# Two-block fp32 transformer kernel: order of gate projections, a mean, a logarithm and output chunks changed

## The diff under test

In each layer of the first block the mean is taken one pair of chunks later and subtracted after the second short convolution. Gate chunks 4 to 7 of branch a go among the rotations and compressed keys, and the output chunks 0 to 3, which followed those, go among the small products: 0 behind the transposed dt, 1 and 2 among the transposes of x, 3 between the first head's decay and the first head. The 16 products with one column for the modulation go just before output chunk 0. VectorE does the logarithm after all rotations instead of before. In the second block the input and forget gates become the third chunk, the chunks behind them are dealt anew, and one gate chunk moves from before the scores to behind the first two. No product is added or dropped.

```diff
-            if n == 5:
+            if n == 6:
                 t.wait_ge(sem["aconv"], at("aconv", 5))
                 accumulate_ones(0, m.ac, "aconv", 0, con("mean")).then_inc(sem["mu"], 1)
...
-        for n in range(8):
+        def project_gate_a(n):
...
+        for n in range(4):
+            project_gate_a(n)
...
         def project_a(n):
             if n == 0:
                 t.wait_ge(sem["gcopy"], at("gcopy", 8))
                 t.wait_ge(sem["anorm"], at("anorm", 8))
+
+                for q in range(2):
+                    for k in range(8):
+                        mm(ps[:, 0, S + 8 * q + k:S + 8 * q + k + 1], m.ada_mixed[q][:, k * P:(k + 1) * P],
+                           con("ones", 1), start=True, stop=True)
             out_product(C_PA + n, ps[:, n, 0:S], m.ac)
...
+                if b == 0 and g == 3:
+                    project_gate_a(4)
+                elif b == 1 and g == 1:
+                    project_gate_a(5)
...
-        project_a(0)
+        project_gate_a(6)
...
-        project_a(1)
+        project_gate_a(7)
...
-        project_a(2)
...
-        project_a(3)
...
-        for n in range(2):
-            for k in range(8):
-                last = mm(ps[:, unit(j), P + 8 * n + k:P + 8 * n + k + 1], m.ada_mixed[n][:, k * P:(k + 1) * P],
-                          con("ones", 1), start=True, stop=True)
         last.then_inc(sem["dtt"], 1)
         j += 1
+        project_a(0)
...
             last.then_inc(sem["xt"], 1)
             j += 1
+            if h % 2 == 1:
+                project_a(1 + h // 2)
...
-        t.wait_ge(sem["outm"], at("outm", 4))
+        t.wait_ge(sem["outm"], at("outm", 3))
...
         decay(0)
         j += 1
+        project_a(3)
         for h in range(16):
...
# VectorE, first block
             conv(m.xc, m.xpad, "xw", "xb", TAPS_B, n, 2, "xconv")
-            if n == 0:
+            if n == 4:
                 centre(1, m.ac, 0, 8)
...
-        v.wait_ge(sem["dtexp"], at("dtexp", 1))
-        log1p(nc, v, m.dtw[:, 1], m.dtw[:, 0], m.dtw[:, 2], m.dtw[:, 3], m.dtw[:, 4])
...
         j += 2
+        v.wait_ge(sem["dtexp"], at("dtexp", 1))
+        log1p(nc, v, m.dtw[:, 1], m.dtw[:, 0], m.dtw[:, 2], m.dtw[:, 3], m.dtw[:, 4])
...
# GpSimd, behind the compressed keys' position terms
+        for n in (6, 7):
+            low(gate_a(n))
...
# TensorE, second block
-        j = pair(E_Q + 2, j)
+        project(E_IF, ps[:, unit(j), 0:S]).then_inc(done, 1)
+        j += 1
+        j = pair(E_IF + 1, j)
...
-        t.wait_ge(sem["copied"], at("copied", 4))
-        j = value_pair(0, j)
+        t.wait_ge(sem["copied"], at("copied", 2))
+        j = pair(E_QM, j)
...
-        j = value_pair(1, j)
+        t.wait_ge(sem["copied"], at("copied", 6))
+        j = pair(E_KM, j)
...
         t.wait_ge(sem["hsd"], at("hsd", 3))
+        j = value_pair(0, j)
+        t.wait_ge(sem["copied"], at("copied", 7))
+        j = value_pair(1, j)
+        t.wait_ge(sem["hsd"], at("hsd", 4))
         j = pair(E_OM, j)
-        t.wait_ge(sem["copied"], at("copied", 9))
-        j = pair(E_OM + 2, j)
         turn_values()
+        for c in range(2):
+            project(E_OM + 2 + c, ps[:, 1, c * S:(c + 1) * S]).then_inc(done, 1)
...
-        t.wait_ge(sem["vtc"], at("vtc", 1))
-        gate_pair(1, 1)
+        t.wait_ge(sem["copied"], at("copied", 11))
+        project(E_GATE + 2, ps[:, 1, 0:S]).then_inc(done, 1)
...
         scores(0)
         scores(1)
+        project(E_GATE + 3, ps[:, 1, S:2 * S]).then_inc(done, 1)
```

More of the change, by code:

```diff
@@ L60 @@
 C_GA = C_VW + 2
-C_CK = C_GA + 8
+C_CK = C_GA + 6
 C_CV = C_CK + 2
-C_PA = C_CV + 2
+C_PA = C_CV + 4
 C_SSM = C_PA + 4
@@ L72 @@
 E_Q = 0
-E_K = 4
-E_V = 5
-E_IF = 6
+E_IF = 2
+E_K = 5
+E_V = 6
 E_QM = 7
@@ L91, in mix1, with gate_a @@
         return i - C_MIX
+    if i < C_PA:
+        return C_CK - C_MIX + [gate_a(n) for n in (6, 7)].index(i)
     if i < C_ATT:
-        return C_CK - C_MIX + [gate_b(n) for n in range(8)].index(i)
-    return C_CK - C_MIX + 8 + [gate_c(n) for n in range(8)].index(i)
+        return FRONT + [gate_b(n) for n in range(8)].index(i)
+    return FRONT + 8 + [gate_c(n) for n in range(8)].index(i)
+def gate_a(n):
+    return C_GA + n + (4 if n >= 6 else 0)
 def gate_b(n):
@@ L110, in out_b @@
     return C_ATT + (2 * n + 3 if n < 6 else n + 8)
-MIX1 = C_CK - C_MIX + 16
-FRONT = C_CK - C_MIX
+FRONT = C_CK - C_MIX + 2
+MIX1 = FRONT + 16
 MIX2 = E_BR
@@ L504, in low_made @@
         def low_made(i):
-            if i < C_CK:
+            if i < C_PA:
                 t.wait_ge(sem["lo_g"], at("lo_g", NF + mix1(i) + 1))
@@ L661, in layer @@
                 t.wait_ge(sem["gcopy"], at("gcopy", n - 1))
-            project(C_GA + n, ps[:, 2 + n % 2, 0:S]).then_inc(done, 1)
+            project(gate_a(n), ps[:, 2 + n % 2, 0:S]).then_inc(done, 1)
+        for n in range(4):
+            project_gate_a(n)
         def out_product(i, out, src):
@@ L1166, in layer, with high_after, keep_gate_a @@
             act(m.vt[:, b], two(ps, b), ACT.Copy)
-        for n in range(NXB):
-            if n % 2 == 0:
-                a.wait_ge(done, done_at(C_GA + n // 2))
-                if n == 0:
[L1171 to L1174, removed]
+        def high_after(i, before):
+            a.wait_ge(landed[stream.slot(l, i)], landed_at(i))
+            a.wait_ge(done, done_at(before))
+            high(i)
+        def keep_gate_a(n):
+            a.wait_ge(done, done_at(gate_a(n)))
+            if n == 0:
+                act(m.gates, ps[:, 2, S:S + P].rearrange("p (a c) -> p a c", a=2)[:, :, 0:48], ACT.Copy)
+            act(m.gate_a[:, n], ps[:, 2 + n % 2, 0:S], ACT.Copy).then_inc(sem["gcopy"], 1)
+        for n in range(NXB):
+            if n % 2 == 0 and n < 12:
+                keep_gate_a(n // 2)
+                if n < 6:
+                    high_after(gate_a(n // 2 + 3), gate_a(n // 2))
+                elif n >= 8:
+                    high_after(gate_a(n // 2 + 2), gate_a(n // 2))
             a.wait_ge(sem["xconv"], at("xconv", n + 1))
@@ L1184, in layer @@
         j += 1
+        keep_gate_a(6)
         a.wait_ge(sem["kc1"], at("kc1", 1))
@@ L1187, in layer @@
         j += 3
+        keep_gate_a(7)
+        a.drain()
         act(m.gate_a[:], m.gate_a[:], ACT.Sigmoid).then_inc(sem["outsg"], 1)
@@ L1194, in layer @@
         for n in range(2):
-            later_high(gate_b(n))
+            high_after(gate_b(n), gate_a(7))
         j += 1
@@ L1212, in square_y @@
                 act(m.sq[:, n], m.yb[:, n], ACT.Square).then_inc(sem["sq"], 1)
[L1214 to L1217, removed]
         decayed(0)
@@ L1615, in layer @@
         j += 2
+        v.wait_ge(sem["dtexp"], at("dtexp", 1))
+        log1p(nc, v, m.dtw[:, 1], m.dtw[:, 0], m.dtw[:, 2], m.dtw[:, 3], m.dtw[:, 4])
+        ts(m.dtw[:, 0], m.dtraw, 0.0, None, ALU.max)
+        v.drain()
+        tt(m.dtw[:, 3], m.dtw[:, 3], m.dtw[:, 0], ALU.add)
+        v.drain()
+        ts(m.dtw[:, 4], m.dtw[:, 3], m.aexp[0:16], -1.0, ALU.mult, ALU.mult).then_inc(sem["dtv"], 1)
         v.drain()
@@ L1650, in first_branch @@
             tt(m.merged[:, n], ps[:, b, 0:S], m.gate_a[:, n], ALU.mult).then_inc(sem["outm"], 1)
+        v.wait_ge(sem["dtt"], at("dtt", 1))
+        nc.vector.tensor_copy(m.dtt, ps[:, bank(j), 0:64]).then_inc(sem["dttc"], 1)
         v.wait_ge(sem["outsg"], at("outsg", 1))
[L1653 to L1659, removed]
+        v.wait_ge(done, done_at(C_PA))
+        tt(m.mod[:, 48:64], ps[:, 0, S:S + 16], par("ada_b", 48, 16), ALU.add)
+        first_branch(0, C_PA, 0)
         v.drain()
@@ L1671, in layer @@
             j += 1
+            if o == 1:
+                first_branch(1 + a, C_PA + 1 + a, 1 + a)
+        low_mix(gate_b(0))
+        low_mix(gate_b(1))
         wide = lambda t, n, k: t.rearrange("p (h d) -> p h d", d=1).to_broadcast([P, n, k])
@@ L1734, in layer @@
         exponent(0)
-        low_mix(gate_b(0))
-        low_mix(gate_b(1))
         for h in range(16):
@@ L1749, in layer @@
             if h == 0:
+                first_branch(3, C_PA + 3, 3)
                 compressed_maxima()
@@ L1989, in layer @@
         j += 1
-        j = pair(E_Q + 2, j)
+        project(E_IF, ps[:, unit(j), 0:S]).then_inc(done, 1)
+        j += 1
+        j = pair(E_IF + 1, j)
+        t.wait_ge(sem["copied"], at("copied", 1))
         project(E_K, ps[:, unit(j), 0:S]).then_inc(done, 1)
         j += 1
-        t.wait_ge(sem["copied"], at("copied", 1))
         project(E_V, ps[:, unit(j), 0:S]).then_inc(done, 1)
         j += 1
[L1996 to L2001, removed]
         def value_pair(q, j):
@@ L2005, in turn_values @@
         def turn_values():
+            t.wait_ge(sem["copied"], at("copied", 9))
             for a in range(2):
-                nc.tensor.transpose(ps[:, 1, a * P:(a + 1) * P], m.va_t[:, a * P:(a + 1) * P], con("ident"))
+                nc.tensor.transpose(ps[:, 0, a * P:(a + 1) * P], m.va_t[:, a * P:(a + 1) * P], con("ident"))
```

(85 more changed lines are left out.)

## What the kernel has to compute

```python
def hybrid_token_mixer(u, w_in, ...):            # first block, per layer, between two SwiGLU FFNs
    proj = u @ w_in                              # a_in, z, xbc, dt, q, k_c, v_c, k_s, v_s, k_w, v_w, gates
    a = silu(layer_norm(causal_dwconv(val * sigmoid(gate), w31), g, b))       # branch a
    dt = softplus(dt + dt_bias)                  # the logarithm; 16 heads of the state-space branch b
    y_b = mamba2_ssd(z, silu(causal_dwconv(xbc, w4)), dt, ...)
    y_c = nsa_attention(rope(q), compress(k_c), compress(v_c), rope(k_s), v_s, rope(k_w), v_w, ...)
    merged = sigmoid(g_a) * (a @ w_a_out) + sigmoid(g_b) * (y_b @ w_b_out) + sigmoid(g_c) * (y_c @ w_c_out)
    return merged @ w_o

def hybrid_layer(x, ...):                        # second block, per layer
    q_a, k_a, v_a, q_m, k_m, v_m, o_m, if_m, gates = split(rmsnorm(x) @ w_in)
    att = sliding_window_attention(partial_rope(rmsnorm(q_a)), partial_rope(rmsnorm(k_a)), v_a)
    log_f = log_sigmoid(f_pre)                   # second logarithm, from if_m; cumulative sums over it
    hm = rmsnorm(mlstm(q_m, k_m, v_m, i_pre, log_f)) * sigmoid(o_m)
    x = x + (sigmoid(g_a) * (att @ w_att) + sigmoid(g_m) * (hm @ w_m)) @ w_out
    return x + relu(rmsnorm(x) @ w_ff1) ** 2 @ w_ff2
```

## Baseline

| | |
|---|---|
| median of 3 runs | 2751.16 us (2743.35 to 2751.27) |
| the profiled execution's own time, its span | 2749.1 us, 2747.4 us |
| TensorE busy, VectorE busy, ScalarE busy, GpSimd busy | 2590.6, 1779.5, 1184.7, 1004.1 us |
| mean granted TensorE clock | 0.977 of full speed |
| chain that ended last | PE 72%, DVE 17%, DVEq 3%, ACT 3% |
| first block, layer 0, 400 to 430 us (mean of branch a) | PE busy 26.80 of 30.00, DVE 28.83 |
| PE's second window-key chunk starts | 433.12 us, after 1.03 us for the low part made at L1862 |
| ScalarE's squares of branch a (L1146), the next high part (L1017) | end 429.64 us, start 429.55 us |
| 479 to 485 us (rotations of the queries on VectorE) | PE busy 3.46 of 6.00 |
| the logarithm of layer 0 (L1927 to L1942) on VectorE | 457.38 to 475.20 us |
| granted clock 515 to 520, 520 to 525, 525 to 530, 530 to 535 us | 0.75, 0.56, 0.78, 0.50 |
| second block, layer 0: 1970 to 1980, 1980 to 1990 us | PE busy 7.53 and 5.93 of 10.00, granted clock 1.00 and 0.66 |
| second block, layer 0: logarithm and sums (L1927 to L2504) on VectorE | 1942.70 to 1971.01 us |

### Profiler output for the unedited kernel

How to read it: one execution, slowest core, us unless ns; L and a number is a source line. 1 busy time by engine, 2 the same in 40 slices (tenths; PEclk the granted TensorE clock), 3 DMA queues, 4 the chain that set the end, 5 groups by cost and what they waited for, 6 DMA issues and landing times.

```text
span 2747.4 us, 50409 instructions
## 1 busy us (share of the span) xinstructions
PE 2590.6 (94%) x19239; PEld 2432.4 (89%) x19244; DVE 1779.5 (65%) x2798; ACT 1184.7 (43%) x1991; POOL 1004.1 (37%) x588
## 2 busy tenths in 40 slices
PE   4999999999999989999999998998898999998999
PEld 3999998788889989989987887998887999887999
DVE  6774799476376585659975754775644676645576
ACT  2444456145254454444542643444542444542444
POOL 2434986100033323368650001432640344640244
PEclk9999999899999999999998999999999999999999
DMA  8775774233477677767542335763533565433564
GB/s 326 259 266 186 260 208 133 79 106 101 131 264 234 184 257 242 240 218 244 148 143 69 100 109 204 265 212 108 147 115 115 154 184 167 146 103 111 149 187 133
DMA packets 131486, 481.27 MB, mean 175 GB/s; under 512 B 14848, under 2 KB 14848, under 8 KB 130560
## 3 DMA queue, kind: packets, MB, share of 16 engines
q1 hardware_dynamic: 107280, 389.12, 46.3%
q0 software_dynamic: 23040, 83.90, 8.5%
q10 hardware_dynamic: 1008, 6.06, 0.6%
HBM read 475.87 MB, written 3.15 MB: 174 GB/s over the span
## 4 chain that ended last, share of the span: by engine, by line
PE 72%; DVE 17%; DVEq 3%; ACT 3%; POOL 2%; issue 2%; DMA 0%; ACTq 0%; SPq 0%; POOLq 0%
PE ps L437 17%; PE ps L439 16%; PE ps L438 16%; DVE ps L1555 5%; PE ps L667 5%; PE ps L2197 2%; PE ps L971 2%; DVEq L1560 2%; PE ps L522 2%; PE ps L2163 1%; POOL ring_parts L1862 1%; DVE ps L1515 1%; PE ps L470 1%; PE ps L891 1%; PE ps L902 1%
## 5 line engine op out<-in xcount | busy, mean ns | idle before, releaser
L438 PE MATMUL ps<-u_parts,high 128*128 128x256 f32 x3840 | 1092.3, 284 | 0.0
L438 PEld LDWEIGHTS ps<-u_parts,high 128*128 128x128 f32 x3840 | 741.1, 193 | 0.4
L1017 ACT ACTIVATE high<-ring 128x1024 fp32r<-128x1024 f32 x437 | 460.6, 1056 | 424.9 <-PE ps L439 337.5
L437 PE MATMUL ps<-ac_parts,high 128*128 128x256 f32 x1920 | 548.7, 286 | 24.0 <-DVE u_parts L1400 13.7
L439 PE MATMUL ps<-ac_parts,ring_parts 128*128 128x256 f32 x1920 | 546.1, 284 | 0.0
L1867 POOL TENSOR_TENSOR ring_parts<-ring,high 128x1024 fp32r<-128x1024 f32 x88 | 225.2, 2559 | 475.8 <-ACT high L1017 475.8
L437 PE MATMUL ps<-h_parts,high 128*128 128x256 f32 x1360 | 392.7, 289 | 6.8 <-POOL ring_parts L1862 4.9
L437 PEld LDWEIGHTS ps<-ac_parts,high 128*128 128x128 f32 x1920 | 367.4, 191 | 30.3 <-issue 21.6
L439 PE MATMUL ps<-h_parts,ring_parts 128*128 128x256 f32 x1360 | 385.7, 284 | 0.0
L1862 POOL TENSOR_TENSOR ring_parts<-ring,high 128x1024 fp32r<-128x1024 f32 x138 | 331.6, 2410 | 115.2 <-ACT high L1017 113.6
L439 PEld LDWEIGHTS ps<-ac_parts,ring_parts 128*128 128x128 f32 x1920 | 366.3, 191 | 0.0
(11 more groups left out here) (435 smaller groups left out, 4682.8 us busy)
## 6 DMA issues: line engine op xcount, KB each, us to landing
ring<-stream_dram SPq DMA_DIRECT2D x736, 512.0 KB, 3.7
xc<-ada_dram POOLq DMA_DIRECT2D x84, 512.0 KB, 5.8
z<-ada_dram POOLq DMA_DIRECT2D x36, 512.0 KB, 6.9
qr<-ada_dram POOLq DMA_DIRECT2D x36, 512.0 KB, 7.2
h_aside<-ac ACTq DMA_DIRECT2D x2, 1024.0 KB, 3.8
eb<-ada_dram POOLq DMA_DIRECT2D x4, 512.0 KB, 5.1
h<-h_aside ACTq DMA_DIRECT2D x2, 1024.0 KB, 5.8
conb<-con_dram ACTq DMA_DIRECT2D x1, 1088.0 KB, 6.4
```

Of the source, the lines that this page charges most:

```text
L437: mm(out, hi, xh, start=start, stop=False, **kw)
L438: mm(out, hi, xl, start=False, stop=False, **kw)
L1017: act(high_of(m, i), chunk_of(m, i), ACT.Copy).then_inc(made, 1)
```

## A guess before measuring

TensorE was taken to bound the kernel where the change acts; -22 us (second block), -24 us (first block) and +18 us (later mean) made -28 us, so 2723 us was expected, between 2704 and 2744.

## Measured

About level: a run takes 0.48% less time than it did.

| | before | after |
|---|---|---|
| median of 20 runs | 2750.22 us | 2735.78 us (2727.87 to 2745.34) |
| ratio after to before | | 0.9952, 95% interval 0.9944 to 0.9961 |
| the profiled execution's own time, its span | 2749.1, 2747.4 us | 2727.87, 2726.2 us |

The change makes the kernel 0.48% faster by the ratio, about 13 us (the medians differ by 14.4), where 28 us were forecast. The profiled execution of after is the fastest of its 20, so its span shows some 7 us more gain than the median. Times of the same kernel differ with the granted clock: 2727.87 us at a mean of 0.981, 2745.34 us at 0.974. So sizes are taken from the timed ratios, and mechanisms from the traces.

A forecast was written before the change was run, and what follows sets the result against it.

The forecast's parts named there:

- Only waits and low clock can be won: Whole kernel: TensorE is busy 2590.6 of 2747.4 us, so only its waits and low-clock stretches can be won.
- Second block, -22 us: Second block: earlier logarithm, a gate chunk behind the scores and a smaller clock dip save 22 us in sum.
- The wait for softmax weights: Second block: the gate chunk behind the scores should cover about 6 of 10.2 us.
- The waits for queries: Second block: waits for normalised and rotated queries, 8.0 and 4.8 us over both layers, go with the earlier logarithm.
- The dip behind them: Second block: with less idle time the clock dip to 0.66 at 1980 us shrinks, some 2 us a layer.
- First block's dealing of large chunks among small products, -24 us: First block: covering the first head's wait, freeing rotations from the logarithm and regaining clock save 24 us in sum.
- term of 12 us for the clock: First block, 515 to 545 us: full-size chunks among small products give back about 6 of 9 us a layer.
- the wait before the first head: First block: output chunk 3, 3.5 us long, covers this wait, 6.3 us over both layers.
- those for rotations: First block: rotations no longer stand behind the 17.8 us logarithm, which saves about 3 us a layer.
- Later mean, +18 us: First block: second window-key chunk stalls TensorE about 11 us, 7 us a layer more idle, plus about 2 at lower clock.
- The slower rival: First block: longer low clock after the stall, dip among heads stays, transposed dt waits; 2762 us, chance of slower 0.07.

## Afterwards

### Why the prediction named the right direction and twice the size

The main cause of the measured outcome: the first block's part of the change gives back what it wins. With the second block's part alone the kernel took 0.9945 of the time before, as much as with the whole change (0.9952). Inside the first block, dealing out the large chunks won about 10 us (0.9908 with the whole change but the mean put back, against 0.9945), and the later mean cost about 12 us (0.9952 against 0.9908), since it makes ScalarE's squares hold up an unrelated weight chunk, for which TensorE stands idle 12.7 us a layer.

- **Only waits and low clock can be won.** Right: TensorE's busy time moved from 2590.6 to 2572.6 us, by products at a higher clock.
- **Second block, -22 us.** Measured -15 us with this part alone (interval about 10 to 20). The profiled execution of the whole change shows 10.8 and 10.4 us, but it is the shortest of 20; over the traces of all kernels a layer of this block took 7 us less on average. The wait for softmax weights fell by 6.0 us as forecast. The waits for queries, forecast to vanish, fell from 12.8 to 8.7 us only: the logarithm is early enough, but two of the rotations' additions behind it took 2.58 and 2.52 us while GpSimd made low parts, where the same additions take 0.43 us otherwise, as all of them did before. The dip behind them stayed (0.69 from 1985 to 1995 us, 0.66 before).
- **First block's dealing of large chunks among small products, -24 us. This is the step that failed**, above all its term of 12 us for the clock, 6 of 9 us a layer. Measured: about 10 us in all. The idle time went as forecast: the wait before the first head (6.3 us) and those for rotations are gone, and the logarithm took 11.5 us in place of 17.8. But the clock did not come back by 6 us a layer. Between 455 and 560 us, in layer 0, 10.2 us were lost to it before, and 6.8, 8.6 and 13.7 us in the three kernels with the new dealing: the whole change, the same with ScalarE's squares moved, and the same with the mean put back (there in the longest of six executions). Two things stood in the way.

  First, a wait that the forecast did not have. The compressed products (the key and value products of 128x60) now start 29 us behind the first rotation of the queries instead of 40, and so TensorE waits 1.2 to 2.2 us there for GpSimd's position sums, which before were ready. A new dip that costs 3.4 to 5.2 us stands around this wait. With 12 of 16 of these sums left out, wait and dip were both gone, and the time fell by 10 to 14 us.

  Second, the 16 one-column products. The output chunk that ran just ahead of the small products of dt and of them is now behind them, and the clock falls under this run although nothing is waited for. With them moved up, to behind a gate chunk among the rotations, no wait for GpSimd was left either, the clock loss was 5.2 us, 5 less than before the change, and the time fell by 15 to 20 us. By the medians some 5 us of this are left for their place; the rest is what taking the wait away gives.

  The forecast had treated the products in between as one kind and never asked which of them stand next to each other, nor whether what they read is ready when they come early.
- **Later mean, +18 us.** The mechanism was right in each link, and the first one was told in the right size: idle 12.7 us in one piece where 11 were forecast, and a granted clock of 0.51 behind it. Moving ScalarE's squares behind the high parts took the stall down to 4.1 us and won 13 us. Up to the rotations of the queries it cost 8.9 us a layer, where 9 were forecast. Its price was mis-sized because it depends on what follows: 12 us within the change, 23 us with the later mean alone on the kernel before. A late TensorE finds GpSimd's sums nearer to ready in the change (1.2 us of wait in place of 2.2, and 3.4 us lost to the clock there in place of 5.2), while on the kernel before it gets a wait and a clock dip that it did not have (2.1 us of wait a layer, and 17.1 us lost in place of 10.2).
- **The slower rival** (the dip among the heads stays, dt is late) did not come: nothing waited for dt, and the clock among the heads was 0.87 and 0.79 from 530 to 540 us, where it had been 0.50.

The Trainium skill, "TensorE: Matmul & The Clock Gate", section "HAM oscillation — how this bites in real kernels", says that gaps in TensorE's work bring it back to the low clock. The stall bears it out (0.00 of 10.00 us busy, then 0.51). The dip behind one-column products goes further than a gap: there TensorE was busy for the whole of the stretch at 0.50. The Trainium skill, "SBUF — State Buffer", section "SBUF: two separate sides", says that VectorE, when it reads two operands in SBUF, and GpSimd lock each other out of a shared pair of ports for a whole instruction. By that rule an addition costs up to one GpSimd subtraction more, and the trace agrees (2.58 us against 0.43, with subtractions of 2.4 us beside it).

The parts add up: -15, -10 and +12 us make the measured -13, where -22, -24 and +18 made -28. They were measured as differences of each other, so the sum checks no part of them.

What stays open: each size rests on medians of 4 to 6 runs, except for the whole change, and the first block's 10 us has an interval that nearly reaches 3 or 17. The traces do not narrow it: from the rotations of the queries to the scores the new dealing gains 11 us over both layers where ScalarE's squares were moved, but 2 us in the trace with the mean put back. How long the dip behind the one-column products lasts is not explained: in the same order of products it cost 1.7 us in one trace and 5.1 in another. So it is not shown that full-size chunks around them shorten it. Whether the late mean with ScalarE's squares moved and the one-column products moved adds up to more than either was not tried.

### What to carry to other kernels

When an engine takes a step later in its list, look for what stands behind the waiter in each other engine's list: here eight squares held up an unrelated weight chunk, and putting them behind the next two high parts and a copy won 13 us. When small products are mixed with large ones to keep the clock, watch first that no wait stands in front of a run of them: moving work up makes TensorE early, and what the run reads must be ready by then. Work that has nothing to wait for, like the one-column products here, is what to put in front of such a wait. A gain at the clock is worth a forecast of its own only with a stretch in the trace where the same mixture already ran at full clock.

### What the runs showed of the hardware

- 16 products of one column (32 instructions), 3.7 us long at full clock, are followed by a granted clock near half although TensorE is never idle: they took 5.72 us at 496.09 us in the kernel with 12 of the 16 position sums left out, and the full chunk behind took 6.70 instead of 3.6 us. When they stood elsewhere, the dip stood there too (0.76 and 0.55 at 475 to 485 us).
- The length of that dip is not set by the order of products: with one-column products and output chunk in the same order, the chunk behind took 6.48 us in one trace, where 510 to 520 us ran at 0.50 and 0.83, and 5.15 us in another, where they ran at 0.82 and 0.84.
- The 32 compressed products of 128x60 (64 instructions) ran at a granted clock of 1.00 in 7.25 us when nothing was waited for between them; with a wait of 2.2 us in their middle the second half alone took 6.55 us, at 0.50 for the most part.
- VectorE's additions with two operands in SBUF take 0.43 us alone and 2.52 to 2.58 us beside GpSimd's subtractions; the logarithm's 13 instructions took 17.8 us with five such subtractions beside them and 11.5 us with two.
